# A hybrid decoder step on 8 cores: memory projections put ahead of the third query tile, a table for the sample sequences, GpSimd's end report put ahead of its feed-forward weight loads

**Profile.** How to read it: one execution, slowest core, us unless ns; L and a number is a source line. 1 busy time by engine, 2 the same in 40 slices (tenths; PEclk the granted TensorE clock), 3 DMA queues, 4 the chain that set the end, 5 groups by cost and what they waited for, 6 DMA issues and landing times.

```text
span 2550.9 us, 38865 instructions; the slowest of 8 cores (2534.4 to 2550.9 us)
## 1 busy us (share of the span) xinstructions
PE 2111.7 (83%) x14600; PEld 1145.2 (45%) x14772; DVE 1812.3 (71%) x3258; ACT 1362.1 (53%) x2572; POOL 537.4 (21%) x1205
## 2 busy tenths in 40 slices
PE   3788754577798899999978888886879889999994
PEld 2565523333344344444435656664434434444441
DVE  3666599973235899999985556553324599999996
ACT  3677661154333865666545565553324566665665
POOL 1344210001210222222221232311211122222210
PEclk9888885688899999999988899998889999999996
DMA  9211200217994411331344122126797213303104
GB/s 189 69 44 47 44 5 1 36 27 120 145 143 59 60 23 29 50 50 16 44 64 91 50 59 59 51 40 98 122 148 103 38 30 50 46 6 50 26 1 148
DMA packets 157372, 158.19 MB, mean 62 GB/s; under 512 B 9328, under 2 KB 128512, under 8 KB 157184
## 3 DMA queue, kind: packets, MB, share of 16 engines
q0 software_dynamic: 97296, 101.25, 28.9%
q1 hardware_dynamic: 59888, 54.45, 7.4%
HBM read 228.90 MB, written 28.02 MB: 101 GB/s over the span
## 4 chain that ended last, share of the span: by engine, by line
PE 56%; DVE 21%; ACT 10%; DMA 5%; issue 5%; POOL 2%; DVEq 0%; SPq 0%; POOLq 0%; ACTq 0%
PE bank L473 18%; PE bank L1250 8%; PE bank L492 8%; PE bank L1011 4%; PE bank L1652 3%; PE bank L859 3%; DMA s_x_kt<-kTc 3%; PE bank L1295 3%; DVE s_cc L570 2%; PE bank L326 2%; DVE s_x L597 2%; DVE s_cc L572 2%; ACT s_x_sq L308 1%; DVE s_x_h L334 1%; DVE s_c_S L1390 1%
## 5 line engine op out<-in xcount | busy, mean ns | idle before, releaser
L473 PE MATMUL bank<-s_f_h,s_wup 128*128 128x512 bf16 (+1 forms) x3442 | 635.0, 342 | 19.9 <-DVE s_x L597 13.3
L473 PEld LDWEIGHTS bank<-s_f_h,s_wup 128*128 128x128 bf16 x3520 | 296.2, 98 | 354.6 <-DVE s_x L597 15.7
L539 ACT COPY s_ext<-bank 128x512 f32<-128x512 f32 (+1 forms) x440 | 222.2, 505 | 233.7 <-PE bank L473 233.7
L492 PE MATMUL bank<-s_yb,s_wdn 128*128 128x512 bf16 (+1 forms) x1748 | 329.6, 345 | 20.8 <-ACT s_cc L542 18.6
L542 ACT ACTIVATE s_cc<-bank,s_cb,s_cw 128x512 f32<-128x512 f32 (+1 forms) x440 | 313.4, 714 | 0.0
L570 DVE SCALAR_TENSOR_TENSOR s_cc<-s_ext,s_cw,s_cc 128x512 f32<-128x512 f32 (+1 forms) x440 | 287.3, 653 | 22.0 <-ACT s_cc L542 19.7
L572 DVE SCALAR_TENSOR_TENSOR s_cc<-s_ext,s_cw,s_cc 128x512 f32<-128x512 f32 (+1 forms) x440 | 289.8, 659 | 15.6
L437 POOL COPY s_tail<-s_ext 128x2 f32<-128x2 f32 x352 | 122.9, 349 | 643.9 <-ACT s_ext L539 642.2
L492 PEld LDWEIGHTS bank<-s_yb,s_wdn 128*128 128x128 bf16 x1760 | 148.8, 99 | 194.4 <-ACT s_cc L542 26.7
L597 DVE TENSOR_TENSOR s_x<-s_x,bank 128x512 f32<-128x512 f32 x384 | 233.6, 681 | 0.0
L550 ACT ACTIVATE s_sa<-s_cc 128x512 f32<-128x512 f32 (+1 forms) x220 | 122.2, 556 | 134.5 <-DVE s_cc L572 133.7
(11 more groups left out here) (414 smaller groups left out, 3363.8 us busy)
## 6 DMA issues: line engine op xcount, KB each, us to landing
s_wup<-ffn_up POOLq DMA_DIRECT2D x20, 1024.0 KB, 14.2
s_x_kt<-kTc POOLq DMA_DIRECT2D x32, 512.0 KB, 20.1
s_x_vt<-vc POOLq DMA_DIRECT2D x32, 512.0 KB, 18.5
s_wdn<-ffn_dn POOLq DMA_DIRECT2D x10, 1024.0 KB, 22.7
s_x<-xT SPq DMA_DIRECT2D x8, 1024.0 KB, 25.7
s_wkv<-wkv POOLq DMA_DIRECT2D x8, 1024.0 KB, 22.9
s_c_sl<-st_gla SPq DMA_DIRECT2D x32, 256.0 KB, 3.3
gla_s<-s_c_sl SPq DMA_DIRECT2D x32, 256.0 KB, 3.1
```

Of the source, the lines that this page charges most:

```text
L473: i = pe(T.matmul(ps[:, :n], f_wup[r][:, k, half, 128 * j:128 * j + 128], f_h[ti][:, k, :], start=(k == 0), stop=(k == KD - 1)))
L492: i = pe(T.matmul(ps[:, :n], f_wdn[r][:, j, 128 * oc:128 * oc + 128], f_yb[si % 2][:, j, :n], start=(j == 0), stop=(j == gs - 1)))
L539: act(A.copy(ev[:, :, 2:L + 2], pv)).then_inc(*ext_ok.done(l, si, j, half))
```

**Starting point.**

| what | value |
|---|---|
| median of 3 runs | 2550.13 us |
| the profiled execution, its time | 2552.68 us |
| its span, slowest core (core 6) | 2550.9 us |
| spans of the 8 cores | 2534.4 to 2550.9 us |
| PE busy | 2111.7 us (83%) |
| DVE busy | 1812.3 us (71%) |
| ACT busy | 1362.1 us (53%) |
| GpSimd busy | 537.4 us (21%) |
| chain that ended last | PE 56%, DVE 21%, ACT 10%, DMA 5%, issue 5% |
| of it DMA `s_x_kt<-kTc` | 3% |
| mean granted TensorE clock, core 6 | 0.908 |

**Reference program.**

```python
def memory_kv(mem, g, w_kv):                       # prompt: keys and values are computed
    k, v = jnp.split(rms_norm(mem, g) @ w_kv, 2, axis=-1)
    ...
def cross_attend(h, mk, mv, w_q, w_o):             # 4 heads of 256
    q = (h @ w_q).reshape(bsz, L, X_HEADS, X_HD)
    s = jnp.einsum('blhd,bmhd->bhlm', q, mk) * (X_HD ** -0.5)
    o = jnp.einsum('bhlm,bmhd->blhd', softmax(s), mv).reshape(bsz, L, D_MODEL)
    return o @ w_o
...
x = x + cross_attend(rms_norm(x), mem_k[l], mem_v[l], w_q[l], w_o[l])
x = x + conv_ffn(rms_norm(x), ...)
```

**Modification.** In `x_walk`, six of the eight memory projections now stand ahead of the norm and queries of the third tile in the order (tile 1), and the last two between its norm and its queries. The sample sequences follow a table that spreads them over items 0 to 13 instead of 0 to 11. The sequences' closing step moves from item 12 to item 14, and the output projection of the sample tokens from item 14 to behind the last item. GpSimd's fence is cut in two: it reports its end first, then waits for the sequences whose slots the first feed-forward weights take (one sequence earlier than before for the `up` weights), issues these loads, and then waits for the others.

```diff
--- before.py
+++ after.py
@@ -232,9 +232,17 @@
     fence_seq = {}
 
     def fence(e, k):
+        arrive(e)
+        passed(e, k)
+
+    def arrive(e):
 
         e.flush()
         e.h.drain().then_inc(fence_sem, 1)
+
+    def passed(e, k):
+
+        e.flush()
         e.h.wait_ge(fence_sem, 5 * (k + 1))
         fence_seq[(e.name, k)] = e.seq
         if known is not None:
@@ -401,7 +409,11 @@
             sp.wait_ge(st_y.at(NTF - 1))
         sp.wait_ge(st_out.at("conv_s", l))
 
-    def pool_ffn_load(l, g):
+    def pool_ffn_first(l):
+        pool.wait_ge(sO_ok.at(l, NSEQ_S - XR + 1))
+        pool_ffn_load(l, 0, sO_ok.at(l, NSEQ_S - XR + 2))
+
+    def pool_ffn_load(l, g, down_free=None):
         r = g % 2
         c0, gs = groups[g]
         upv = I["ffn_up"][l].rearrange("k p n -> p k n")
@@ -411,7 +423,9 @@
         for half in range(2):
             c = half * FFN + 128 * c0
             pool(G.dma_start(out=f_wup[r][:, :, half, :128 * gs], in_=upv[:, :, c:c + 128 * gs])).then_inc(*ld_wup[r].dma(l, g, half))
-        G.dma_start(out=f_wdn[r][:, :gs, :], in_=I["ffn_dn"][l][c0:c0 + gs].rearrange("j p n -> p j n")).then_inc(*ld_wdn[r].dma(l, g))
+        if down_free is not None:
+            pool.wait_ge(down_free)
+        pool(G.dma_start(out=f_wdn[r][:, :gs, :], in_=I["ffn_dn"][l][c0:c0 + gs].rearrange("j p n -> p j n"))).then_inc(*ld_wdn[r].dma(l, g))
 
     def pool_ffn(l):
         pool.wait_ge(tail0_ok.at(l))
@@ -687,18 +701,17 @@
     x_items = [(ti, hd) for ti in range(x_last) for hd in range(4)]
     NIX = len(x_items)
 
+    x_seq_count = (1, 1, 1, 1, 0, 1, 2, 2, 1, 1, 2, 1, 1, 1, 0, 0)
+
     def x_seqs(i):
 
-        upto = lambda j: min(((j + 1) * NSEQ_S + NIX - 5) // (NIX - 4), NSEQ_S)
-        return range(upto(i - 1) if i else 0, upto(i))
+        return range(sum(x_seq_count[:i]), sum(x_seq_count[:i + 1]))
 
     def x_walk(square, norm, q, mn, mkv, score, rest, seq, wo, seq_end, fsquare, fnorm):
 
         square(0), norm(0), mn(), q(0), square(1), norm(1)
-        mkv(0), q(1), square(2), norm(2)
-        mkv(1), mkv(2), mkv(3), square(3), q(2), norm(3)
-        for g in range(4, 8):
-            mkv(g)
+        mkv(0), q(1), mkv(1), mkv(2), mkv(3), square(2), mkv(4), mkv(5), norm(2)
+        mkv(6), mkv(7), square(3), q(2), norm(3)
         score(0)
         for i in range(NIX):
             ti, hd = x_items[i]
@@ -720,10 +733,9 @@
                 wo(ti - 1)
             if hd == 2 and ti + 3 < NTX:
                 q(ti + 3)
-            if i == NIX - 4:
+            if i == NIX - 2:
                 seq_end()
-            if i == NIX - 2:
-                wo(x_last)
+        wo(x_last)
         wo(x_last - 1)
 
     def none_x(*a):
@@ -751,8 +763,7 @@
                 for g in range(4, 8):
                     pool.wait_ge(st_kv[kv_slot[g]].at(l, g))
                 pool(G.dma_start(out=x_wo[:], in_=I["wo"][l].rearrange("k p n -> p k n"))).then_inc(*ld_wo.dma(l))
-        pool.wait_ge(sO_ok.at(l, NSEQ_S - XR + 2))
-        pool_ffn_load(l, 0)
+        pool.flush()
 
     def sp_x(l):
         Y.dma_start(out=m_memT[:], in_=I["memT"].rearrange("k p m -> p k m")).then_inc(*ld_mem.dma(l, 0))
@@ -3070,7 +3081,9 @@
                 pool_gla()
                 fence(pool, 4)
             pool_x(l)
-            fence(pool, 2 + 3 * l)
+            arrive(pool)
+            pool_ffn_first(l)
+            passed(pool, 2 + 3 * l)
             pool_ffn(l)
             fence(pool, 3 + 3 * l)
```

**Effect.** The edit saved 2.3% of the run time.

| | before | after |
|---|---|---|
| median | 2551.3 us | 2493.99 us |
| ratio, 95% interval | | 0.9767 [0.9753, 0.9781] |
| the profiled execution, its time | 2552.68 us | 2492.74 us |
| its span, slowest core (core 6 in both) | 2550.9 us | 2490.9 us |
| spans of the 8 cores | 2534.4 to 2550.9 us | 2480.2 to 2490.9 us |

The kernel became 57 us faster; the forecast was 2507 us, in a range of 2490 to 2530.

What follows compares the result with a forecast made beforehand. TensorE's waits for cached keys in attention were taken as the bound; 15 us waiting, 6 us clock and 1 to 2 us of filled gaps gave 22 us a layer, 44 in all: 2507 us, range 2490 to 2530.

Steps and rivals of the forecast that it cites:

- The bound: Attention phase: TensorE sets the pace except where it waits for sample sequences' cached keys, 19.9 and 21.0 us in the layers.
- The term for waiting: TensorE's key waits in attention: about 15 us a layer returns, with 4 to 6 us of waiting left in each.
- gaps filled with projections: Projections in the gap of the norm's squares, with sample tokens' output projection beside the last softmax: another 1 to 2 us.
- The term for the clock: Matmuls in the slowed stretches around the key waits: 6 us a layer returns, perhaps 8 with the stretch behind.
- The weights of the two halves: Attention loads: earlier projections come some 20 us ahead, transfers use 12 to 15; the table also asks for sequences later.
- The way to the other side: Sequences pushed to items 10 to 13 meet unlanded keys, plus a late weight load: 10 us a layer, 2570 us; slower 0.04.
- The report's place: GpSimd's early report at the fence brings nothing by itself, as GpSimd reached the fence long before TensorE.

**Why the prediction was right, and where a term of it was too small.**

The main cause of the measured 57 us is that TensorE, in the attention phases, no longer stands waiting for the cached keys of the sample sequences, and no longer runs at a lowered clock after those waits. In the mean of 8 cores and over both layers, the waits for keys fell from 38.5 to 6.9 us, which is 32 of the 35 us of idle time that went; the busy time for the same matmuls fell by another 22 us. Both halves of the change act on these waits. With the table that spreads the sequences over the items and the later end, but the loads as late as before, the kernel took 2499.17 us, 49 us less than the kernel before on the same chip, and 14.1 us of the waits for keys were left. With the memory projections put early alone it took 2523.74 us, 25 us less, and 12.8 us of them were left. With the later end alone it took 2549.57 us (ratio 0.999 [0.9978, 1.0001]), so the end by itself isn't what did it.

- **The bound was right.** The prediction took TensorE's waits for keys, 19.9 and 21.0 us in the two layers on the slowest core, as the place where the change acts. They fell to 7.5 and 1.7 us on the same core, and 56.5 of the 57.6 us by which the cores' spans fell in the mean lie in the two attention phases (238.0 and 237.6 us before, 210.6 and 208.5 us after).
- **The term for waiting was nearly right.** It was put at 15 us a layer, and 1 to 2 us more for gaps filled with projections and for the end. TensorE's idle time in a phase fell from 34.3 to 16.9 us, 17.5 us a layer, of which the waits for keys gave 15.8 us and the others about 1.5 us. That 4 to 6 us of waits for keys would be left in each layer was right in the mean of the slowest core (4.6 us) and slightly high for the mean of 8 cores (3.5 us). They moved to the last two sequences; the largest is 7.0 us.
- **The term for the clock was too small.** It was put at 6 us a layer, from two stretches of 20 us in the first layer with a granted clock of 0.83 and 0.69. The busy time for the same matmuls fell from 203.5 to 192.7 us, 10.8 us a layer, and the mean clock of the phases rose from 0.905 to 0.974. The stretch behind those two, in the first layer, and three stretches of the second were slow as well in the kernel before (lines below this list). Busy time by the missing share of the clock, the prediction's own working, gives 8.9 us for three stretches of the first layer and 10.0 us for these of the second, as an estimate. The prediction named 8 us for the first layer and put 6 us a layer into its sum. This term carries 9 to 10 us of the 13 by which the kernel beat the forecast of 2507 us, the idle time the rest; the measured time lies only 4 us above the lower end of the range.
- **The weights of the two halves were wrong.** The prediction put first that the projections' move brings the transfers forward by 12 to 15 us, and let the table add to it. The projections' order alone gained 25 us, half of what the table and the end gain without it. The `wo` load did start 19 us earlier, but the fifth sequence's keys only 9.5 us earlier, as they then wait for the first sequence's slot. On the waits for keys the two halves are equals (12.8 and 14.1 us left of 38.5) and overlap: 25 and 49 us sum to 74, together they gave 54 on the same chip and 57 in the first comparison. What the table with its end has more is outside those waits: TensorE's other waits are 21.4 us over both layers against 32.5 before and 34.9 with the order alone, and the busy time is 7 us shorter than with the order alone, at a higher clock.
- **The projections act through the transfers.** With their order alone and GpSimd made to hold the loads, the ratio was 0.9977 [0.9944, 1.0009] instead of 0.990 [0.987, 0.993], and 28.6 us of waits for keys were back over both layers. The few microseconds that stayed gained go with waits for keys that were still 10 us shorter than the 38.5 us before, as the output weights were still issued 7 us earlier. The filled gaps themselves saved no idle time: the waits for the norms' squares fell by 5.8 us, and those for VectorE's results (the normalized rows and the attention's) rose by 6.7 us.
- **The way to the other side didn't come, but its mechanism is real.** The prediction's rival was that pushed-back sequences meet keys that haven't landed, since four slots cap how far loads run ahead. With only the first half of the table, which crowds two sequences into each of items 6 to 10, exactly this came: waits of 9.21, 1.55 and 4.79 us around 740 us in the first layer, and a profiled execution of 2531.11 us, about 22 us below the kernel before. The table as it was made has two sequences in only three items (6, 7 and 10) and met it only at the last two sequences, with one wait of 7.0 us in the first layer.
- **The report's place was rightly put at zero.** With GpSimd's single fence put back in the changed kernel it took 2494.58 us against 2493.99, with attention phases of 210.8 and 208.5 us against 210.6 and 208.5.

The stretches of the kernel before on which the clock term rests, beside the two that the prediction used: one of the first layer, then three of the second (start and end us, length, busy time of PE, PEld, DVE, ACT, POOL, granted clock, DMA share, GB/s):

```profile
700.00:720.00 20.00, 15.99 (x120) 7.59 (x122) 9.11 (x15) 7.88 (x16) 3.19 (x4) 0.80 1.12 150
```

```profile
1830.00:1850.00 20.00, 12.21 (x73) 5.36 (x74) 2.67 (x4) 2.87 (x6) 6.59 (x8) 0.74 1.02 156
1850.00:1870.00 20.00, 12.33 (x107) 6.27 (x108) 2.67 (x4) 4.97 (x10) 3.19 (x4) 0.79 1.15 155
1870.00:1890.00 20.00, 13.98 (x96) 5.82 (x97) 4.55 (x7) 9.52 (x18) 3.19 (x4) 0.70 1.15 153
```

On the clock, the Trainium skill, page "TensorE: Matmul & The Clock Gate", section "HAM oscillation — how this bites in real kernels", says of a matmul kernel with few rows, whose bursts of matmuls each wait for a transfer, that the waits throttle the engine again and again, and advises to restructure the loop so that the engine stays at its full clock. The traces agree: a clock of 0.69 in the stretch at 680 us with 10.82 us busy before, and 1.00 with 18.04 us busy after.

**What to carry to other kernels.**

Where a small ring of buffers feeds work that is interleaved with large matmuls, the pace at which the ring's items are asked for counts as much as when the loads start: here either alone took away about two thirds of the waits. Put large blocks of other work between the items and don't ask for more in a row than the loads bring. Spread the whole list, as a relief at its start alone moves the waits to its end. Price a wait of TensorE with the clock it costs, in every stretch around it and in each layer: here each layer lost 17.5 us of idle time and 10.8 us of busy time with it. And when two runs with parts of a change gain different amounts, sum TensorE's waits by cause before saying which wait made the difference.

**What the runs showed of the hardware.**

The two levels of the clock show in single groups of the same matmuls. Four 128x512 score matmuls (start us, us, what) took 1.87 us in the kernel before, just after two key waits, at a granted clock of 0.50, which is the 1.2 GHz level, and 1.02 us in the kernel after, where no wait for keys came before it, at a granted clock of 1.00, which is 2.4 GHz:

```profile
703.09 1.87 PE L889 MATMUL bank<-s_x_qa,s_KT 128*128 128x512 bf16 x4
```

```profile
654.05 1.02 PE L900 MATMUL bank<-s_x_qa,s_KT 128*128 128x512 bf16 x4
```

The clock fell behind short waits too. On core 6 of the kernel before, the granted clock was 1.00 from 680 to 685 us, TensorE then stood 2.45 us for keys, and in the 0.58 us of matmuls behind that wait the clock was 0.55. It was 0.50 in the matmuls behind the next waits, of 6.44 and 2.09 us. On core 5 it fell from 1.00 to 0.50 behind a wait of 2.24 us, while on cores 0 and 1 it was 1.00 both before and behind waits of 2.01 and 2.04 us. The price of a wait in this kernel is therefore not its length alone.

Moving the same bytes earlier didn't slow them: in the full stretches the core moved 150 to 158 GB/s before (660 to 720 us) and 152 to 155 GB/s after (640 to 700 us), at DMA shares of 1.07 to 1.14 and of 1.09 to 1.10. The Trainium skill, page "DMA: Bandwidth & Descriptors", section "Issuing engines are not separate DMA queues", says that transfers of all issuing engines share the same 16 DMA engines; the traces agree: before the change the 256 KB stores of the projected values, which SyncE issues beside GpSimd's loads, took 10.9 us to land in the median, and the mixer's stores of the same size 3.1 us.
